# One-element activations ahead of ScalarE's table changes in the mixer of a hybrid decoder layer

## What was changed

A small helper remembers which of two kinds of functions (silu with tanh, or ln with exp) was asked for last. When the other one is asked for, it issues an activation of one element per partition from a constant table into a spare column of a small tile, ahead of the waits of the operation proper. The table load then stands before this activation. Each of these small activations waits for the one before it. The timetables of all engines stay, and Copy and Square activations do not call the helper.

```diff
+        warm = ca[:, 17:18]
...
         def act(e, ffn):
+            functions = [None, 0]
+
+            def tables_for(func):
+
+                if functions[0] != func:
+                    if functions[1]:
+                        e.wait_ge(s["warm"], functions[1])
+                    e.activation(out=warm, in_=tc("ones")[:, 0:1], func=func).then_inc(s["warm"], 1)
+                    functions[0], functions[1] = func, functions[1] + 1
+
...
             def tanh_f(j, idx):
 
+                tables_for(AF.Silu)
                 prod_wait((j, "f", idx))
...
             def silu_q(j, idx):
+                tables_for(AF.Silu)
                 prod_wait((j, "q", idx))
...
             def silu_g(j, idx):
+                tables_for(AF.Silu)
                 prod_wait((j, "g", idx))
...
             def ln_f(j, h):
+                tables_for(AF.Ln)
                 n = 4 * j + h
                 e.wait_ge(s["ea"], EV[j, "f", h][1])
...
             def exps(j, h):
+                tables_for(AF.Ln)
                 n = 4 * j + h
                 e.wait_ge(s["scan"], n + 1)
...
             def ln_s():
+                tables_for(AF.Ln)
                 e.wait_ge(s["ea"], EV[0, "f", "s"][1])
...
             def exps_s():
+                tables_for(AF.Ln)
                 e.wait_ge(s["scans"], 1)
...
             def root_tokens(j):
 
+                tables_for(AF.Ln)
                 e.wait_ge(s["sqA"], 4 * j + 4)
...
             def root(w):
 
+                tables_for(AF.Ln)
                 n = MSN[w]
```

More of the change, by code:

```diff
@@ L80 @@
     "d_x0 d_x1 d_gbc d_bbc d_bpg d_p0 d_y0 d_t0 d_t1 "
-    "pe_wo r1 st mv t2 rs2 lnc lnr hb pe_g pe_u sg act pe_dn radd gsc bsc "
+    "pe_wo r1 st mv t2 rs2 warm lnc lnr hb pe_g pe_u sg act pe_dn radd gsc bsc "
     "pTb pe_gt pe_pp bp0 bp gsig gmul y cm").split()
```

## The computation

```python
proj = (x @ w_in).astype(f32)
qa, fa, ia, ga, qb, kb, vb, gb = jnp.split(proj, cuts, axis=-1)
f = lb + (1.0 - lb) * jax.nn.sigmoid(fa)
o_a, s_a_new = gated_recurrence(silu(qa), 1.0 - f, ia, jnp.log(f), s_a)   # per head
# inside: b = cumsum(log f); q * exp(b); k * exp(-b); scores, state, chunk by chunk
o_a = o_a * lax.rsqrt(jnp.mean(jnp.square(o_a), -1, keepdims=True) + NORM_EPS) * a_norm_g
o_a = o_a * jax.nn.silu(ga)
o_b, s_b_new = gated_recurrence(rope(qb), rope(kb) * B_HEAD_DIM ** -0.5, vb, logd, s_b)
o_b = (o_b - mu) * lax.rsqrt(var + NORM_EPS) * b_norm_g + b_norm_b
o_b = o_b * jax.nn.silu(gb)
mix = jnp.concatenate([o_a, o_b], -1) @ w_out
h = layer_norm(DN_ALPHA * x + mix, ln1_g, ln1_b)
ffn = (jax.nn.silu(h @ w_ffn_gate) * (h @ w_ffn_up)) @ w_ffn_down
h = layer_norm(DN_ALPHA * h + ffn, ln2_g, ln2_b)
y = h + jax.nn.sigmoid(h @ w_ple_gate + b_ple_gate) * (p @ w_ple_proj)
```

## The kernel as it stood

| | before |
|---|---|
| time, median of 3 runs | 1069.57 us (1068.96 to 1070.49) |
| the profiled execution's own time | 1070.13 us |
| its span, slowest core (all: 1062.4 to 1068.6) | 1068.6 us |
| busy: TensorE, VectorE, ScalarE, GpSimd | 967.1, 682.2, 345.8, 325.3 us |
| chain that ended last: TensorE, VectorE, DMA, issue, ScalarE | 68%, 11%, 7%, 7%, 3% |

### Its profile

One profiled execution on the slowest core, in us unless ns is written; L12 is line 12 of the kernel. 1 busy time (PEld: TensorE's weight loads), 2 busy tenths in 40 slices (PEclk: granted clock), 3 DMA queues, 4 the chain that ended last, 5 costly groups with the idle time before them and its releaser, 6 DMA issues.

```text
span 1068.6 us, 17345 instructions; the slowest of 8 cores (1062.4 to 1068.6 us)
## 1 busy us (share of the span) xinstructions
PE 967.1 (91%) x5188; PEld 473.7 (44%) x5188; DVE 682.2 (64%) x1087; ACT 345.8 (32%) x652; POOL 325.3 (30%) x266
## 2 busy tenths in 40 slices
PE   5888878768888986899999999999999999899997
PEld 2443433335344442344445445454454464444543
DVE  0388797987766667788854344565443343787875
ACT  1557356444747563222111111111111101233322
POOL 5535553145532042032244001322013000243444
PEclk9999999999999999899999999999999999999999
DMA  9826765666533165375666101633014000233343
GB/s 288 272 65 158 197 187 155 137 177 174 135 130 93 41 196 151 85 187 159 168 186 202 48 1 32 205 117 121 1 52 132 1 1 10 55 104 100 101 112 105
DMA packets 103291, 129.31 MB, mean 121 GB/s; under 512 B 66336, under 2 KB 71840, under 8 KB 103200
## 3 DMA queue, kind: packets, MB, share of 16 engines
q1 hardware_dynamic: 67296, 119.27, 38.1%
q10 hardware_dynamic: 35904, 8.92, 4.6%
HBM read 94.87 MB, written 17.83 MB: 105 GB/s over the span
## 4 chain that ended last, share of the span: by engine, by line
PE 68%; DVE 11%; DMA 7%; issue 7%; ACT 3%; POOL 3%; DVEq 1%; SPq 0%; ACTq 0%; POOLq 0%
PE psb L1633 15%; PE psb L1646 14%; PE psb L1664 14%; PE psb L700 6%; PE psb L1685 5%; PE psb L1610 5%; PE psb L691 4%; DMA stage<-wd 2%; PE psb L1691 1%; DMA R<-wl 1%; DVE SQ L1236 1%; DMA stage<-wu 1%; DVE LF L1179 1%; DMA nsa_s<-R 1%; PE psb L775 1%
## 5 line engine op out<-in xcount | busy, mean ns | idle before, releaser
L1633 PE MATMUL psb<-hT,wgs 128*128 128x512 bf16 (+2 forms) x880 | 179.7, 347 | 2.9 <-ACT sgt L1762 2.9
L1664 PE MATMUL psb<-wds,actb 128*128 128x512 bf16 x748 | 178.8, 380 | 3.7 <-DVE actb L1879 2.0
L1646 PE MATMUL psb<-hT,wus 128*128 128x512 bf16 (+2 forms) x880 | 179.7, 347 | 0.0
L1879 DVE TENSOR_TENSOR actb<-sgt,psb 128x512 bf16<-128x512 f32 (+2 forms) x110 | 66.7, 607 | 168.9 <-PE psb L1646 156.8
L1890 DVE TENSOR_TENSOR R<-psb,R 128x512 f32<-128x512 f32 x204 | 137.6, 689 | 45.8 <-PE psb L1664 37.3
L1762 ACT ACTIVATE sgt<-psb 128x512 f32<-128x512 f32 (+2 forms) x110 | 58.5, 531 | 327.6 <-PE psb L1633 312.9
L1633 PEld LDWEIGHTS psb<-hT,wgs 128*128 128x128 bf16 x880 | 85.8, 98 | 85.3 <-issue 3.8
L1646 PEld LDWEIGHTS psb<-hT,wus 128*128 128x128 bf16 x880 | 86.1, 98 | 76.1 <-issue 0.3
L1945 POOL TENSOR_TENSOR rs<-t2a,cm 128x1 f32<-128x1 f32 x34 | 43.9, 1291 | 243.9 <-DVE t2a L1820 243.9
L1664 PEld LDWEIGHTS psb<-wds,actb 128*128 128x128 bf16 x748 | 73.0, 98 | 86.1 <-issue 5.3
L700 PE MATMUL psb<-R 128*128 128x512 bf16 x384 | 90.2, 379 | 7.3 <-DVE EB L1235 7.3
(11 more groups left out here) (179 smaller groups left out, 1298.0 us busy)
## 6 DMA issues: line engine op xcount, KB each, us to landing
stage<-wl SPq DMA_DIRECT2D x23, 512.0 KB, 5.1
stage<-wd SPq DMA_DIRECT2D x22, 512.0 KB, 5.3
stage<-wg SPq DMA_DIRECT2D x20, 512.0 KB, 4.9
stage<-wu SPq DMA_DIRECT2D x20, 512.0 KB, 5.4
xsl<-xp SPq DMA_DIRECT2D x16, 512.0 KB, 4.6
yp<-R SPq DMA_DIRECT2D x16, 512.0 KB, 3.0
stage<-xT SPq DMA_DIRECT2D x10, 512.0 KB, 5.6
R<-wl SPq DMA_DIRECT2D x9, 512.0 KB, 8.6
```

Source lines behind the costliest of these rows:

```text
L1633: r = e.matmul(ps[B_G][:, 0:n], lhsT=wgs[G % 2][:, k, hs(c)], rhs=hT[:, k, t0:t0 + n], start=(k == 0), stop=(k == 7))
L1646: r = e.matmul(ps[bank][:, 0:n], lhsT=wus[G % 2][:, k, hs(c)], rhs=hT[:, k, t0:t0 + n], start=(k == 0), stop=(k == 7))
L1664: r = e.matmul(ps[B_D[q]][:], lhsT=actb[(G * NB + b) % 2][:, c, hs(t - BTILES[b][0])], rhs=wds[G % 2][:, c, half(q)], start=(c == 0), stop ...
L1879: e.tensor_tensor(out=actb[(G * NB + b) % 2][:, c, 0:n], in0=sgt[m % 2][:, 0:n], in1=ps[u_bank(G, m)][:, 0:n], op=ALU.mult).then_inc(s["ac ...
```

## Expected

It took the mixer as bound by a chain of waits with no engine full, then TensorE. Loads 3.8 plus 0.7, less 0.8, gave 3.7 us at most; transfers and VectorE's list left 2.4: 1067.2 us, 8 in 10 between 1064.6 and 1070.8.

## Measured

Change in run time: -0.28%.

| | before | after |
|---|---|---|
| time, median | 1069.54 us (13 runs) | 1067.21 us (13 runs) |
| ratio of the times | | 0.9972, 95% interval 0.9962 to 0.9982 |
| span in the profiled execution, slowest core | 1068.6 us | 1066.9 us |
| the same, mean of the eight cores | 1065.9 us | 1063.0 us |
| busy: TensorE, VectorE, ScalarE, GpSimd | 967.1, 682.2, 345.8, 325.3 us | 969.5, 680.3, 350.1, 326.9 us |

The kernel is 0.28% faster. The medians are over all runs, while ratios leave out runs in which a die ran at a lowered clock, and means over cores leave out pairs of cores that did (the others are called undisturbed).

The account below looks back on a forecast made before the run.

Parts of the forecast that it names:

- Which loads can be hidden: Mixer: only table loads following idle time, some four of the logarithm's eight and the root's four.
- The load at 321.71 us: Mixer, table load on the path: hiding it was to save 1.28 us, one of three making 3.8 us.
- The load at 50.27 us: Mixer, table load on the path with 1.94 us of idle before it: hiding it was to save 1.28 us.
- added switch: Sample's exp at 63.09 us: one load more, near 1.5 us of ScalarE time, charged nothing because TensorE seems to have slack.
- The load at 186.27 us: Mixer, table load on the path with 2.20 us of idle before it: hiding it was to save 1.28 us.
- the other logarithm loads: Mixer: the logarithm's other hidden loads have 1.4 us of idle time between them, of which 0.7 us was counted as gain.
- The small activations: Mixer, where ScalarE is already late: each adds about 0.21 us; some four on the path cost 0.8 us.
- TensorE sets the pace in the channel mixer: From the channel mixer on: TensorE sets the pace, and this part should take the time it took.
- The way to a slower time: Added switch delays evictions and sample work, small activations hit, transfers swallow gains: near 1072.0 us; slower by over 0.2%: 0.12.

## Afterwards

### Why the prediction was right, and where its steps missed

The forecast was 1067.2 us, a gain of 2.4 us, because table loads that followed a wait would stand ahead of it and be hidden by it. Measured were 1067.21 us, a ratio of 0.9972 (0.9962 to 0.9982). The mechanism is right. That the sum came out this close is partly luck. It counted three loads on the path, at 50, 186 and 322 us, of which only the last kept its worth in the kernel after, within 0.25 us; two parts that it did not count, 0.62 and about 0.7 us, made up for the rest.

**The main cause.** A table load of 1.28 us stood behind ScalarE's wait for TensorE at the roots of head group B, where VectorE and TensorE then wait for ScalarE. In front of the wait it costs nothing. The stretch of VectorE's work from 315 to 365 us fell from 49.92 to 48.27 us on all eight cores. With small activations ahead of only the first root of block 5 and the sample's root it is 48.28; with all of them behind the waits it rose to 50.19; with them only in head group A it stayed at 49.90. This 1.65 us is the part shown without doubt. In the time of the kernel with only these two small activations no gain shows (ratio 0.9996, 0.9966 to 1.0026). But the profiled spans of the undisturbed cores agree with it: 1063.2 us over 34 cores of the five kernels that hide these two loads, 1066.0 over 22 cores of the three that do not, each uncertain by 0.5 to 0.7.

**A second part, through TensorE's clock.** Before, TensorE stood idle for 2.14 us near 364 us, waiting for ScalarE, which was late by the rest of the load. In some cores the granted clock was low afterwards. TensorE's timeline in the kernel before, on core 6 and then on core 7:

```profile
365.72 1.53 PE L775 MATMUL psb<-ob,tabs 128*128 128x512 f32 x2 [2.14 <-ACT ob L1019]
367.05 3.18 PE L700 MATMUL psb<-R 128*128 128x512 bf16 x8
```

```profile
366.44 1.10 PE L775 MATMUL psb<-ob,tabs 128*128 128x512 f32 x2 [2.14 <-ACT ob L1019]
367.37 1.89 PE L700 MATMUL psb<-R 128*128 128x512 bf16 x8
```

The windows of core 6 before (stretch, its length, TensorE's busy time and instructions, granted clock, the transfers' share and GB/s):

```profile
362.00:364.00 2.00, 1.58 (x8) 1.00 0.55 106
364.00:366.00 2.00, 0.28 (x1) 1.00 0.13 25
366.00:368.00 2.00, 2.00 (x5) 0.56 0.00 0
368.00:370.00 2.00, 2.00 (x7) 0.59 0.00 0
370.00:372.00 2.00, 2.00 (x9) 1.00 0.90 143
```

And core 6 of the kernel after:

```profile
364.59 1.10 PE L776 MATMUL psb<-ob,tabs 128*128 128x512 f32 x2 [1.52 <-ACT ob L1038]
365.52 1.89 PE L701 MATMUL psb<-R 128*128 128x512 bf16 x8
```

A granted clock of 0.56 over two microseconds is the lower of the two levels, 1.2 of 2.4 GHz, for nearly all of them, and the product took 3.18 us instead of 1.89. The stretch of VectorE's next ten instructions took 9.56 us instead of 7.87. This happened in 9 of 24 cores of the three kernels that leave the load behind the wait (the kernel before, head group A alone, all small activations behind the waits; idle time 2.14 to 2.29 us), once among them with 10.33 us, and in none of 40 cores of the five kernels that hide it (1.52 us in each). Of the undisturbed cores alone it is 7 of 22 and none of 34. So the hiding also removes a loss of about 1.7 us that falls on some cores; over the 24 cores that is ((8 x 1.69) + 2.46) / 24 = 0.7 us. This is an average over kernels: the profiled execution of before had the loss on one core only, which is 0.2 us of its mean. There the kernel after is 1.1 us faster between 365 and 413 us, uncertain by 0.5, and what the other 0.9 us are stays open. Over all kernels this stretch takes 46.95 us on the 40 cores and 47.9 on the 24, 0.9 us less and uncertain by 0.3, which agrees with the 0.7.

The two parts, 1.65 and 0.7, make 2.3 us, against 2.3 by the medians and 3.0 by the ratio, whose interval goes from 1.9 to 4.1. The agreement is no closer than that, as the time is that of the slowest core and the parts are means.

**Which loads can be hidden.** The prediction took only those with idle time ahead of them, which is right, and of the roots' loads before 340 us only the one at 321.71 us for the path. That is right too: those near 291 and 339 us had 1.82 and 1.41 us of idle time ahead, and hiding them changed no stretch of VectorE around them by more than 0.03 us.

**The load at 321.71 us** was counted as 1.28 us. Measured 1.27, of which 0.24 is lost again by 359 us.

**The load at 50.27 us** was counted as another 1.28 us, since the chain of waits ran through it. This step failed in the measured kernel. From an eviction of v to the scan that follows the logarithm, VectorE took 2.37 us on seven of eight cores before, and 1.67 to 3.31 us after, 2.40 on the mean. ScalarE was no longer late, but TensorE was: ahead of the scan, VectorE's ordered list has a second eviction of v, which waits for TensorE's product. VectorE's timeline before on core 0, with head group A's small activations alone on core 4, and with the whole change on core 5:

```profile
49.80 1.28 DVE L1092 CAST v<-psb 128x512 bf16<-128x512 f32 x2
52.16 1.23 DVE L1179 TENSOR_TENSOR_SCAN LF<-epsb,LF 128x512 f32<-128x512 bf16 x1 [1.09 <-ACT LF L926]
```

```profile
50.04 1.27 DVE L1113 CAST v<-psb 128x512 bf16<-128x512 f32 x2
51.23 1.21 DVE L1200 TENSOR_TENSOR_SCAN LF<-epsb,LF 128x512 f32<-128x512 bf16 x1
```

```profile
49.08 0.68 DVE L1112 CAST v<-psb 128x512 bf16<-128x512 f32 x1
51.78 0.69 DVE L1112 CAST v<-psb 128x512 bf16<-128x512 f32 x1 [2.03 <-PE psb L692]
52.39 1.21 DVE L1199 TENSOR_TENSOR_SCAN LF<-epsb,LF 128x512 f32<-128x512 bf16 x1
```

On the second of these cores the load is hidden nearly whole, 1.19 us against 2.36. The three kernels with all of group A's small activations ahead of the waits (the whole change, group A alone, and the whole change without the added switch) show what goes with it. On the 8 of their 24 cores that kept TensorE's full clock near 48 us, the stretch takes 1.20 to 1.47 us; on the 16 at the lower level for a while it takes 1.61 to 3.31, 2.43 on the mean. So the load can be hidden there, and what was missing is TensorE's product in time; why its clock was low on all eight cores of the kernel after stays open. The kernel before had five cores at the lower level too, but there the wait for ScalarE covered most of it. The chain of waits names only the wait that ended last.

**The load at 186.27 us**, the third 1.28 us, was right at its place. VectorE's scan behind it waited 1.09 us for ScalarE on every core before and at most 0.15 after; on core 7, before and then after:

```profile
188.48 1.22 DVE L1179 TENSOR_TENSOR_SCAN LF<-epsb,LF 128x512 f32<-128x512 bf16 x1 [1.09 <-ACT LF L926]
```

```profile
187.17 1.21 DVE L1199 TENSOR_TENSOR_SCAN LF<-epsb,LF 128x512 f32<-128x512 bf16 x1
```

Over all eight kernels 182 to 196 us takes 13.05 us with it hidden and 14.2 without, 1.15 less, uncertain by 0.2; 0.9 us of it is still there at 315 us (uncertain by 0.4). But the kernel after is not ahead at 315 us, as it was behind by 182 us: with small activations throughout group A, 53 to 182 us takes 129.6 us on the mean of four kernels and 128.8 in the four without them, a difference that is uncertain by 0.5. So head group A's part in itself is worth 0 within about 1 us, and its time ratio alone is 0.9998 (0.9973 to 1.0023). The 0.7 us for the other logarithm loads is not seen.

**The load that the prediction left out** is the sample's root of head group B at 362.70 us, with 0.73 us of idle time ahead. It lies behind the 340 us to which the prediction looked; the mixer goes on further, and the last load of a root stands at 419.43 us. It gave 0.62 us, and the second part above.

**The small activations** were charged 0.21 us each where ScalarE is late. The next activation starts 0.11 us after one starts, and moved behind the waits two of them lengthened their stretches by 0.14 and 0.15 us. The price of one was about 1.5 times too large. How many lie on the path stays open: four were counted; the 0.8 us up to 182 us, at 0.15 us each, would be five or six, an estimate as uncertain as these 0.8 us.

**The added switch** at the sample's exp was charged nothing. Right: VectorE's state step at 82 us starts at 82.3 us with it and at 82.4 without. That tanh and exp had shared a set before, with no load between the tanh at 62.59 us and the exp at 63.09, agrees with the Trainium skill, page "ScalarE activation tables: per-element evaluation and per-set limits", section "Table sets in the compiler and the runtime", by which loads are placed for the greedy longest run. Asking for silu's set by name cuts such a run, and the kernel has 34 loads instead of 33.

**TensorE sets the pace in the channel mixer.** Right: 413 to 950 us takes 536.8 us before and 536.9 after.

**The way to a slower time** (1072.0 us) needed late evictions behind the added switch, small activations that hit, and gains swallowed by transfers, all together. Only the second may have occurred in part, ahead of 182 us; the added switch delayed nothing, and from 196 to 315 us nothing was swallowed within 0.4 us.

### What to carry to other kernels

A table load can be moved from behind a wait to in front of it with a one-element activation, and pays where two things hold: there is idle time ahead of the load, and nothing but ScalarE holds up the next engine. Look for the second on that engine: how long did it wait for ScalarE, what stands ahead on its own list, and is that as late on other cores? Here two of 32 small activations carried the measurable gain in the mixer, and a third, near 186 us, won 1.15 us that the rest of its head group spent again. At the others, as far as they were followed, the load was not behind a wait, or VectorE did not wait for it, or a product at TensorE's lower clock came as late as the load had.

### What the runs showed of the hardware that was not expected

The granted clock of TensorE can halve for about 3 us after an idle time of only 2.14 us, in some cores and not in others at the same instruction (9 of 24), and didn't in 40 cores after 1.52 us. So on some cores a wait of 0.6 us on another engine decided on 1.7 us more. The same is seen near 48 us, where TensorE waits for the gate's silu 2.4 to 3.2 us before and 2.6 to 3.4 after, and its next product takes up to 3.4 us instead of 1.73: in 5 of 8 cores before, in all 8 after. In three cores the clock stayed full there after 2.41, 2.41 and even 3.05 us, so the length of the idle time alone doesn't decide.

The stretches between fixed instructions of head group B agree on eight cores to 0.02 us, while the starts of the same instructions differ by 6 us between cores. A change of 0.3% that twelve runs of each kernel hardly resolve can be read from one profile of each, if such stretches are compared. The reading has to be made on all cores: near 50 us core 7 alone waited 0.36 us for ScalarE in the kernel before, where six of the others waited 0.75 to 1.09.
